# Gate table of the dense experts: 8-token broadcast operations replaced by three tensor_scalar operations a token, and 12 stores of 64 tokens for 24 of 32

## The chip, the core and the metric

The program runs on one core of a Trainium2 chip. The metric is the device time of one execution in microseconds (us). The core has five engines with queues of their own: TensorE (PE in the profile, its weight loads PEld), VectorE (DVE), ScalarE (ACT), GpSimd (POOL) and SyncE (SP), which here only issues transfers. They synchronise by counting semaphores.

## What is computed

One encoder layer over 1024 + 256 tokens of width 1024: gated linear attention and a Fourier branch, merged and layer-normed, then a channel mixer of product-key experts. The change lies in the channel mixer. Its core in the reference:

```python
qh = (xb @ w_pq).reshape(t, PEER_HEADS, 2, PEER_QDIM // 2)
s = jnp.einsum('thpc,hpkc->thpk', qh, peer_keys)
s_top, i_top = lax.top_k(s, PEER_TOPK)
cand = s_top[:, :, 0, :, None] + s_top[:, :, 1, None, :]
cand_idx = i_top[:, :, 0, :, None] * PEER_NKEYS + i_top[:, :, 1, None, :]
best, pos = lax.top_k(cand.reshape(...), PEER_TOPK)
idx = jnp.take_along_axis(cand_idx.reshape(...), pos, axis=-1)
g = jax.nn.softmax(best, axis=-1)          # 8 heads * 16 = 128 experts a token, out of 16384
a = gelu(einsum('td,ted->te', xb, peer_u[idx]))
out = einsum('te,ted->td', g * a, peer_v[idx])
```

An expert's number is i * 128 + j with i and j below 128. So the gates of one token are a 128 x 128 table G[j, i] that is the sum over the token's 128 picks of g * onehot_j * onehot_i.

## The kernel before

The stages run one behind the other, each a block that ends with all engines meeting: `project`, `gated_attention`, `fourier`, `merge`, `mix_norm` (the first layer norm, result h), `best_keys`, `best_pairs`, `dense_gates`, `experts`, `final_norm`. The 1280 tokens are TT = 10 tiles of 128. The first DT = 6 tiles (ND = 768 tokens) are "dense": all 16384 experts are computed for them on TensorE and weighted with the gate table. The last GT = 4 tiles are "fetched": their picked rows are gathered in `experts`.

`mix_norm` works a tile at a time. VectorE leaves h in `y` (two buffers); ScalarE copies it, for a fetched tile first to `h_nat` (L862), then scaled to `acc` (L863); TensorE transposes it and ScalarE and VectorE split the result into `h_hi` and `h_lo`.

`best_pairs` has VectorE as its busiest engine: a chain of top-16 searches and one-hot sums for each tile, linked by semaphores, that leaves `gij` (gate, i, j of the 128 picks, a token to a partition). For every tile TensorE transposes the three 128 x 128 parts (L1332), so that a pick stands on a partition and a token on a column; ScalarE copies them to `g_hi` (L1199) and `ij` (L1200), all float16; VectorE then makes the low part `g_lo` (L1303, function `g_low`). `g_low` of tile t - 1 stands at the head of tile t in VectorE's queue, and a last one behind tile 9. For a fetched tile VectorE also writes `soft` and `expert` (L1293, L1294).

`dense_gates` takes 768 tokens in bodies of BODY = 64 tokens, each of NO = 8 groups of OCT = 8 tokens. For a group VectorE makes, by four `tensor_tensor` operations over 128 x 1024 elements, where element (n, t) of a row lies at 8 n + t: `hot_i` (is i equal to n, L1404), `hot_j` (L1407), and `hot_g` for the high and low part of the gate (`hot_i` times the broadcast gate, L1409 and L1410). `hot_j` and `hot_g` have RING = 3 buffers; L1407 waits for TensorE to have finished the group three back. TensorE then does two matmuls a token (L1425, L1426), `hot_j` as weights and `hot_g` as the moving operand, 128 x 128 each, and reads both with a step of 8 elements. Four tokens fill a PSUM bank (a quad); ScalarE copies a quad to `out` (L1439), which has two halves of HALF_T = 32 tokens; SyncE stores each half to `gate_scratch` in memory (L1388), 24 transfers of 2 MB, whose contiguous pieces are 32 * 4 * 4 = 512 bytes. The stage ends when the last store has landed. The first body is written out, nine run in a loop of three rounds with TURNS = 3 bodies each, two more are written out. ScalarE copies `h_nat` to unused parts of `h_hi` and `h_lo` at the head of the stage (L1443), from where `experts` reads it.

`experts` loads a slice of `gate_scratch` for each of 32 groups of experts.

Of the kernel before, what the change touches and what calls it, by code (L numbers as in the profile page):

```python
# [32 lines left out]
P = 128  # L33
# [5 lines left out]
D = 1024  # L39
# [190 lines left out]
def gated_attention(nc, A, R):  # L230
# [3 lines left out]
    with ExitStack() as c:  # L234
# [129 lines left out]
        def _(dve):  # L364
# [84 lines left out]
            dve.wait_ge(consts, 16 * 5)  # L449
# [7 lines left out]
        def _(pe):  # L457
            pe.wait_ge(consts, 16 * 5)
# [338 lines left out]
def linker(dve, sem):  # L797

    chain = [0]

    def link(ins):
        chain[0] += 1
        ins.then_inc(sem, 1)
        dve.wait_ge(sem, chain[0])
    return link


def mix_norm(nc, A, R):


    with ExitStack() as c:
# [13 lines left out]
        consts, w_hi_ok, w_lo_ok, mm, ax_ok, y_ok, v_ok, sq_ok, h_ok, t_mm, acc_ok, hi_ok, lo_ok, dve_in = [  # L825
            sem("o_" + n) for n in "consts w_hi_ok w_lo_ok mm ax_ok y_ok v_ok sq_ok h_ok t_mm acc_ok hi_ok lo_ok dve_in".split()]
# [3 lines left out]
        def _(sp):  # L830
# [10 lines left out]
            for t in range(2, TT):  # L841
                sp.wait_ge(y_ok, t - 1)
                sp.dma_start(x[:, t % 2], A["x"][t]).then_inc(x_in[t % 2], 16)

        @block.scalar
        def _(act):
# [8 lines left out]
            for t in range(TT):  # L855
# [5 lines left out]
                if t >= DT:  # L861
                    act.activation(R.h_nat[:, t - DT], y[:, t % 2], ACT.Copy)  # L862
# [5 lines left out]
        def _(dve):  # L868
# [4 lines left out]
            link = linker(dve, dve_in)  # L873
            dve.wait_ge(consts, 48)
# [20 lines left out]
        def _(pe):  # L895
            pe.wait_ge(consts, 48)
# [215 lines left out]
def best_pairs(nc, A, R):  # L1112
# [6 lines left out]
    with ExitStack() as c:  # L1119
# [21 lines left out]
        s_g = sb("b_s_g", [P, D], f32)  # L1141

# [5 lines left out]
        consts, dve_in, dif_ok, exp_ok, gij_ok, t_mm, t_ev, g_lo_ok = [sem("b_" + n) for n in  # L1148
            "consts dve_in dif_ok exp_ok gij_ok t_mm t_ev g_lo_ok".split()]
# [5 lines left out]
        LOOPED = DT // 2  # L1155
        block = c.enter_context(nc.Block())
# [24 lines left out]
        def _(act):  # L1181
# [7 lines left out]
            def tile(t, s, peeled, _):  # L1189
# [3 lines left out]
                else:  # L1193
# [24 lines left out]
        def _(dve):  # L1218
# [9 lines left out]
            dve.wait_ge(consts, 32)  # L1228
# [4 lines left out]
            def tile(t, s, peeled, fetched):  # L1233
                count = [0]

                def link(ins):
                    count[0] += 1
                    ins.then_inc(dve_in, 1)
                    wait_apart(dve, dve_in, LINKS * t + count[0])
# [36 lines left out]
                if not (isinstance(t, int) and t == 0):  # L1276
                    wait_apart(dve, t_mm, t)
# [28 lines left out]
            g_low(TT - 1, (TT - 1) % 2)  # L1306

        @block.tensor
        def _(pe):
            pe.wait_ge(w_lo_ok, KW)  # L1310
            pe.wait_ge(p_lo_ok, 1)
            pe.wait_ge(consts, 32)

            def tile(t, s, peeled, _):
# [12 lines left out]
                last.then_inc(e_mm, 1)  # L1327
                pe.wait_ge(gij_ok, t + 1)
# [20 lines left out]
def dense_gates(nc, A, R):  # L1349
# [3 lines left out]
    with ExitStack() as c:  # L1353
        sb = lambda n, s, d: c.enter_context(nc.sbuf_tensor(n, s, d))
        sem = lambda n: R.stack.enter_context(nc.semaphore(n))
        OCT, RING, HALF_T, QUAD = 8, 3, 32, 4
        BODY = 2 * HALF_T
        row = sb("g_row", [P, NKEYS], f32)
        iota = sb("g_iota", [P, NKEYS, OCT], f16)
        hot_i, hot_j = sb("g_hot_i", [P, NKEYS, OCT], f16), sb("g_hot_j", [P, RING, NKEYS, OCT], f16)  # L1360
        hot_g = sb("g_hot_g", [P, RING, 2, NKEYS, OCT], f16)
        out = sb("g_out", [P, 2, N_GROUPS, HALF_T, I_GROUP], f32)
        ps = c.enter_context(nc.psum_tensor("g_ps", [P, 4, QUAD, NKEYS], f32))
        consts, hot_ok, i_ok, mm, ev = [sem("g_" + n) for n in "consts hot_ok i_ok mm ev".split()]
# [16 lines left out]
        def _(sp):  # L1381
            sp.dma_start(row[:], A["iota"].rearrange("(a n) -> a n", a=1).to_broadcast([P, NKEYS])).then_inc(consts, 16)

# [5 lines left out]
            for h in range(2):  # L1389
                sp.wait_ge(stored[h], 16 * (ND // BODY))  # L1390

        @block.vector
        def _(dve):
            dve.wait_ge(consts, 16)
            dve.tensor_copy(iota[:], row[:].rearrange("p (n a) -> p n a", a=1).to_broadcast([P, NKEYS, OCT])
                            ).then_inc(i_ok, 1)
            dve.wait_ge(i_ok, 1)
# [531 lines left out]
```

## Time and profile before

| | |
|---|---|
| median of 3 runs | 4618.02 us (4616.85 to 4623.83) |
| span of the profiled execution, first to last instruction | 4614.7 us |
| busy share of the span: PE / DVE / ACT / POOL | 82% / 73% / 28% / 21% |
| stage `best_pairs` | about 1566 to 1972 us |
| stage `dense_gates` | 1972 to 2348.7 us |
| stage `experts` | 2348.7 to about 4562 us |

A busy share is a mean over stages that have different limits, so the stages are read one by one. A duration in the profile goes from an instruction's start to its end, and the next instruction of the engine may start before that end; so what an instruction costs its engine is the distance of the starts. Times of a timeline row are its start from the begin of the span and its duration.

### The profile page before, as it was taken

The page shows a single profiled execution, that of the slowest core. Times are in us where ns is not written, and L with a number is a line of the kernel's source. Part 1 is how long each engine was busy: PE and PEld are TensorE (multiplying, and loading weights), DVE is VectorE, ACT ScalarE, POOL GpSimd, SP SyncE. Part 2 cuts the span into 40 slices and gives each one's busy share as a digit, 9 for nine tenths or more (in the row PEclk, how much of TensorE's full clock was granted, in tenths as well). Part 3 has the DMA queues.
Part 4 walks back from the last instruction along what each step waited for, and adds up shares of the span by engine and source line. Part 5 has one row for each costly group of instructions (what it writes and reads, how often), then busy time and mean ns, then how long its engine had stood idle before and what let it go on. Part 6 is the DMA issues. An engine that isn't in the chain of part 4 may idle for free. (4 is left out here: it accounts for less than half of the span.)

```text
span 4614.7 us, 58881 instructions
## 1 busy us (share of the span) xinstructions
PE 3770.5 (82%) x19550; PEld 2045.0 (44%) x19550; DVE 3353.4 (73%) x5560; ACT 1271.7 (28%) x2566; POOL 989.7 (21%) x1048
## 2 busy tenths in 40 slices
PE   7946667997899233389989999999999999999994
PEld 3525543553455111156644444444444445444442
DVE  1043341222589799976659999999999999999998
ACT  2132132222233111133333333333333323333321
POOL 0000000000000000000024434443444444444444
PEclk9966588998999567655579999999999999999997
DMA  2200012101110100034478898898888888888885
GB/s 87 82 3 0 0 79 101 42 14 64 43 41 26 58 0 0 0 108 134 142 252 327 327 335 316 330 341 320 322 338 330 325 334 331 332 335 330 326 321 191
DMA packets 234207, 852.35 MB, mean 185 GB/s; under 512 B 15952, under 2 KB 115088, under 8 KB 162704
## 3 DMA queue, kind: packets, MB, share of 16 engines
q0 software_dynamic: 73728, 536.90, 30.9%
q1 hardware_dynamic: 160400, 314.42, 19.6%
q8 instruction: 46, 0.75, 0.1%
q14 instruction: 33, 0.27, 0.0%
HBM read 790.45 MB, written 60.82 MB: 184 GB/s over the span
## 5 line engine op out<-in xcount | busy, mean ns | idle before, releaser
L69 PE MATMUL x_ps_v<-x_v_hi,x_w_hi 128*128 128x512 f16 x1536 | 605.8, 394 | 134.5 <-DVE x_w_lo L1648 73.9
L1547 POOL DMA_INDIRECT x_rows<-in_peer_uv,x_index x512 | 589.9, 1152 | 408.1 <-POOL x_index L1544 393.1
L1618 DVE SCALAR_TENSOR_TENSOR acc<-x_rows,x_share,acc 128x1024 f32<-128x1024 f32 x512 | 655.3, 1280 | 0.0
L1702 PE MATMUL x_ps_a<-h_hi,x_u_hi 128*128 128x256 f16 (+1 forms) x2048 | 620.2, 327 | 16.7 <-ACT x_u_hi L1560 16.7
L1703 PE MATMUL x_ps_a<-h_lo,x_u_hi 128*128 128x256 f16 (+1 forms) x2048 | 620.1, 327 | 0.0
L1544 POOL COPY x_index<-expert 128x1 uint32 (+1 forms) x512 | 337.8, 660 | 1260.9 <-DVE acc L1618 868.3
L70 PE MATMUL x_ps_v<-x_v_lo,x_w_hi 128*128 128x512 f16 x1536 | 603.6, 393 | 0.0
L71 PE MATMUL x_ps_v<-x_v_hi,x_w_lo 128*128 128x512 f16 x1536 | 602.2, 392 | 0.0
L1571 ACT ACTIVATE x_dots<-x_dots 128x1 f32<-128x1 f32 x512 | 103.9, 203 | 1333.7 <-DVE x_dots L1636 1333.7
L1208 POOL TENSOR_TENSOR b_hits_iota<-b_hits_iota,top_i 128x2048 f16<-128x2048 f16 x10 | 38.4, 3842 | 1917.8 <-DVE b_hits_iota L1274 1917.8
L1636 DVE CUSTOM_DVE_ANT_0 x_rows<-h_lo,x_rows 128x1024 f32<-128x1024 f32 x256 | 312.5, 1221 | 121.1 <-DMA x_rows<-in_peer_uv,x_index 120.4
L1707 PE MATMUL x_ps_a<-h_hi,x_u_lo 128*128 128x256 f16 (+1 forms) x2048 | 374.6, 326 | 0.0
L1425 PE MATMUL g_ps<-g_hot_g,g_hot_j 128*128 128x128 f16 x768 | 318.4, 415 | 7.6 <-DVE g_hot_g L1410 7.6
L1426 PE MATMUL g_ps<-g_hot_g,g_hot_j 128*128 128x128 f16 x768 | 318.6, 415 | 0.0
L1636 DVE CUSTOM_DVE_ANT_0 x_rows<-h_hi,x_rows 128x1024 f32<-128x1024 f32 x256 | 311.4, 1217 | 4.4 <-DMA x_rows<-in_peer_uv,x_index 4.2
L69 PEld LDWEIGHTS x_ps_v<-x_v_hi,x_w_hi 128*128 128x128 f16 x1536 | 154.4, 101 | 346.8 <-issue 100.9
L1702 PEld LDWEIGHTS x_ps_a<-h_hi,x_u_hi 128*128 128x128 f16 x2048 | 200.7, 98 | 154.4 <-ACT x_u_hi L1560 17.7
L1703 PEld LDWEIGHTS x_ps_a<-h_lo,x_u_hi 128*128 128x128 f16 x2048 | 200.7, 98 | 136.5 <-issue 1.7
L1707 PEld LDWEIGHTS x_ps_a<-h_hi,x_u_lo 128*128 128x128 f16 x2048 | 200.4, 98 | 132.4
L71 PEld LDWEIGHTS x_ps_v<-x_v_hi,x_w_lo 128*128 128x128 f16 x1536 | 155.0, 101 | 196.0 <-issue 26.0
L70 PEld LDWEIGHTS x_ps_v<-x_v_lo,x_w_hi 128*128 128x128 f16 x1536 | 154.7, 101 | 185.4 <-issue 21.9
L1672 DVE SCALAR_TENSOR_TENSOR acc<-x_ps_v,acc 128x1024 f32<-128x1024 f32 x192 | 233.7, 1217 | 2.2 <-PE x_ps_v L71 2.2
(279 smaller groups left out, 6747.9 us busy)
## 6 DMA issues: line engine op xcount, KB each, us to landing
x_u_st<-in_peer_u_t SPq DMA_DIRECT2D x128, 512.0 KB
x_v_st<-in_peer_v SPq DMA_DIRECT2D x128, 512.0 KB
gate_scratch<-g_out SPq DMA_DIRECT2D x24, 2048.0 KB, 8.7
x_gate<-gate_scratch SPq DMA_DIRECT2D x32, 1024.0 KB
x_gate<-gate_scratch SPq DMA_DIRECT2D x32, 512.0 KB, 4.2
m_w_st<-in_w_merge SPq DMA_DIRECT2D x8, 1536.0 KB, 6.4
k_w_st<-in_w_route SPq DMA_DIRECT2D x16, 576.0 KB, 3.7
x_rows<-in_peer_uv,x_index POOLq DMA_INDIRECT x512
```

What stands on the lines that cost most here:

```text
L69: pe.matmul(out, lhs_hi, rhs_hi, start=first, stop=False)
L70: pe.matmul(out, lhs_hi, rhs_lo, start=False, stop=False)
L71: return pe.matmul(out, lhs_lo, rhs_hi, start=False, stop=last)
L1425: pe.matmul(ps[:, q % 4, u], hot_j[:, s, :, t], hot_g[:, s, 0, :, t], start=True, stop=False)
L1426: last = pe.matmul(ps[:, q % 4, u], hot_j[:, s, :, t], hot_g[:, s, 1, :, t], start=False, stop=True)
L1544: pool.tensor_copy(index[:, m % RING:m % RING + 1], R.expert[:, tile, bass.ds(hk, 1)]).then_inc(index_ok, 1)
L1547: pool.indirect_dma_start(rows[:, m % RING], None, uv_all, bass.IndirectOffsetOnAxis(ap=index[:, m % RING:m % RING + 1], axis=0)).then_inc ...
L1618: dve.scalar_tensor_tensor(R.acc[:, DT + tile], rows[:, r, D:2 * D], share[:, s:s + 1], R.acc[:, DT + tile], ALU.mult, ALU.add).then_inc(v ...
L1636: dve.tensor_tensor_reduce(out=rows[:, k % RING, 0:D].rearrange("p (k c) -> p k c", k=KO), in0=h_rows(R, tile), in1=rows[:, k % RING, 0:D] ...
L1702: pe.matmul(out, u_hi[:, e, ko], R.h_hi[:, ko, t], start=ko == 0, stop=False)
L1703: pe.matmul(out, u_hi[:, e, ko], R.h_lo[:, ko, t], start=False, stop=False)
L1707: last = pe.matmul(out, u_lo[:, e, ko], R.h_hi[:, ko, t], start=False, stop=ko == KO - 1)
```

## The change

`dense_gates`: for each token VectorE does three `tensor_scalar` operations of 128 x 128 elements. The token's i, j and gate are [128, 1] operands, one value for each partition (in what follows: pointer operands): `hot_j` = (iota == j), `hot_g` high = (iota == i) * g_hi, `hot_g` low = (iota == i) * g_lo. `iota` is one row of 128 float16. A token's rows are contiguous, for VectorE and for TensorE. RING is 4, HALF_T 64, BODY 128, TURNS 1: six bodies, of which one is written out and five run in a loop. 12 stores of 4 MB with pieces of 1024 bytes.

Since pointer operands are float32 here, `ij`, `g_hi` and `g_lo` are float32 and hold the 768 dense tokens only. In `best_pairs` ScalarE therefore rounds the gate to float16 in a buffer `g_16` first and copies that to `g_hi` after `ij`; for the four fetched tiles the transposes, the ScalarE copies and `g_low` are left out.

`h_nat` is gone: SyncE stores the fetched tiles' h from `y` to memory in `mix_norm` and loads it into the parts of `h_hi` and `h_lo` in `dense_gates`. `consts` and `dve_in` semaphores are shared by the stages; that changes thresholds, no instruction.

```diff
@@ mix_norm
+            for t in range(DT, TT):
+                sp.wait_ge(h_ok, t + 1)
+                sp.dma_start(R.h_dram[t - DT], y[:, t % 2]).then_inc(h_out[t % 2], 16)
+            for s in range(2):
+                sp.wait_ge(h_out[s], 16 * GT // 2)
...
-                if t >= DT:
-                    act.activation(R.h_nat[:, t - DT], y[:, t % 2], ACT.Copy)
...
+                if t >= DT + 2:
+                    dve.wait_ge(h_out[t % 2], 16 * ((t - DT) // 2))
@@ best_pairs
+                if fetched:
+                    return
                 wait_apart(act, t_mm, t + 1)
-                act.activation(R.g_hi[:, bass.ds(t * P, P)], ps[:, s, 0:P], ACT.Copy, scale=GSCALE)
-                act.activation(R.ij[:, :, bass.ds(t * P, P)], ps[:, s, P:3 * P].rearrange("p (a b) -> p a b", a=2),
-                               ACT.Copy).then_inc(t_ev, 1)
+                act.activation(g_16[:], ps[:, s, 0:P], ACT.Copy, scale=GSCALE).then_inc(g_16_ok, 1)
+                act.activation(R.ij[:, :, bass.ds(t * P, P)], ps[:, s, P:3 * P].rearrange("p (a b) -> p a b", a=2), ACT.Copy)
+                wait_apart(act, g_16_ok, t + 1)
+                act.activation(R.g_hi[:, bass.ds(t * P, P)], g_16[:], ACT.Copy).then_inc(t_ev, 1)
...
-                if isinstance(t, int) and t == 0:
+                if isinstance(t, int) and (t == 0 or t > DT):
                     pass
                 else:
                     g_low(t - 1, 1 - s)
...
-            g_low(TT - 1, (TT - 1) % 2)
@@ dense_gates
-        OCT, RING, HALF_T, QUAD = 8, 3, 32, 4
+        OCT, RING, HALF_T, QUAD = 8, 4, 64, 4
...
-        TURNS = 3
+        TURNS = 1
...
+            for tile in range(GT):
+                sp.dma_start(h_rows(R, tile), R.h_dram[tile].rearrange("p (k c) -> p k c", k=KO)).then_inc(h_in, 16)
...
-                    toks = bass.ds(BODY * n + OCT * o, OCT)
-                    each = lambda ap: ap.rearrange("p (a t) -> p a t", a=1).to_broadcast([P, NKEYS, OCT])
-                    dve.tensor_tensor(hot_i[:], iota[:], each(R.ij[:, 0, toks]), ALU.is_equal).then_inc(i_ok, 1)
                     if not first or o >= RING:
                         dve.wait_ge(mm, 2 * (NO * n + o - RING + 1))
-                    dve.tensor_tensor(hot_j[:, s], iota[:], each(R.ij[:, 1, toks]), ALU.is_equal)
-                    dve.wait_ge(i_ok, NO * n + o + 2)
-                    dve.tensor_tensor(hot_g[:, s, 0], hot_i[:], each(R.g_hi[:, toks]), ALU.mult)
-                    dve.tensor_tensor(hot_g[:, s, 1], hot_i[:], each(R.g_lo[:, toks]), ALU.mult).then_inc(hot_ok, 1)
-                    dve.wait_ge(hot_ok, NO * n + o + 1)
+                    for u in range(OCT):
+                        tok = bass.ds(BODY * n + OCT * o + u, 1)
+                        dve.tensor_scalar(hot_j[:, s, u], iota[:], R.ij[:, 1, tok], None, ALU.is_equal)
+                        dve.tensor_scalar(hot_g[:, s, u, 0], iota[:], R.ij[:, 0, tok], R.g_hi[:, tok], ALU.is_equal, ALU.mult)
+                        last = dve.tensor_scalar(hot_g[:, s, u, 1], iota[:], R.ij[:, 0, tok], R.g_lo[:, tok],
+                                                 ALU.is_equal, ALU.mult)
+                    last.then_inc(hot_ok, 1)
...
-                        pe.matmul(ps[:, q % 4, u], hot_j[:, s, :, t], hot_g[:, s, 0, :, t], start=True, stop=False)
+                        pe.matmul(ps[:, q % 4, u], hot_j[:, s, t], hot_g[:, s, t, 0], start=True, stop=False)
...
-            for tile in range(GT):
-                act.activation(h_rows(R, tile), R.h_nat[:, tile].rearrange("p (k c) -> p k c", k=KO), ACT.Copy)
```

Line numbers of the changed kernel are about 16 higher in these stages. VectorE's queue in the loop of `dense_gates`, before (ISA and REGISTER_ALU are register instructions that work out an address or a threshold):

```order
715 L1404 TENSOR_TENSOR g_hot_i<-g_iota,ij 128x1024
716 L1406 ISA
717 L1407 ISA
718 L1407 TENSOR_TENSOR g_hot_j<-g_iota,ij 128x1024
719 L1408 REGISTER_ALU
720 L1409 REGISTER_ALU
721 L1409 TENSOR_TENSOR g_hot_g<-g_hot_i,g_hi 128x1024
722 L1410 REGISTER_ALU
723 L1410 TENSOR_TENSOR g_hot_g<-g_hot_i,g_lo 128x1024
```

and now:

```order
1063 L1423 ISA
1064 L1423 TENSOR_SCALAR g_hot_j<-g_iota,ij 128x128
1065 L1424 ISA
1066 L1424 TENSOR_SCALAR g_hot_g<-g_iota,ij,g_hi 128x128
1067 L1425 REGISTER_ALU
1068 L1425 TENSOR_SCALAR g_hot_g<-g_iota,ij,g_lo 128x128
```

Before, these rows serve eight tokens; now they serve one, with one register instruction ahead of each operation.

VectorE's queue from the end of `best_pairs` into `dense_gates`, before:

```order
675 L1293 COPY soft<-b_gij 128x128
676 L1294 SCALAR_TENSOR_TENSOR expert<-b_gij 128x128
677 L1303 SCALAR_TENSOR_TENSOR g_lo<-b_ps,g_hi 128x128
678 L1119 UNCONDITIONAL_BRANCH
679 L1392 UNCONDITIONAL_BRANCH
680 L1395 CAST g_iota<-g_row 128x1024
681 L1404 TENSOR_TENSOR g_hot_i<-g_iota,ij 128x1024
```

and now:

```order
672 L1304 COPY soft<-b_gij 128x128
673 L1305 SCALAR_TENSOR_TENSOR expert<-b_gij 128x128
674 L1121 UNCONDITIONAL_BRANCH
675 L1410 UNCONDITIONAL_BRANCH
676 L1413 CAST g_iota<-g_row 128x128
677 L1423 TENSOR_SCALAR g_hot_j<-g_iota,ij 128x128
```

The low part of the last tile is gone, and the cast covers 128 elements a partition where it covered 1024. In the first body, which is written out, no register instruction stands between the operations.

## Rows read from the trace of the kernel before

**Rows 1.** Windows: us, busy us (instructions) of PE, PEld, DVE, ACT, POOL; clock; DMA share; GB/s.
```profile
2100.00:2200.00 100.00, 100.00 (x428) 62.17 (x427) 68.78 (x107) 31.70 (x53) 0.00 (x0) 0.50 0.52 147
```

**Rows 2.** Waits from 1972 to 2345 us: us in total, times, longest.
```profile
DVE g_hot_j L1407 <- PE g_ps L1426: 93.0, 91, 1.1
```

**Rows 3.** Timeline, first operation of `dense_gates` on VectorE.
```profile
1976.03 0.69 DVE L1404 TENSOR_TENSOR g_hot_i<-g_iota,ij 128x1024 f16<-128x1024 f16 x1
```

**Rows 4.** Timeline, end of `dense_gates` and first transfer of `experts`.
```profile
2338.35 0.41 PE L1426 MATMUL g_ps<-g_hot_g,g_hot_j 128*128 128x128 f16 x1
...
2339.56 0.37 SPq L1388 DMA_DIRECT2D gate_scratch<-g_out  x1
2348.69 0.84 SPq L1501 DMA_DIRECT2D x_u_st<-in_peer_u_t  x2
```

**Rows 5.** VectorE groups by line and shape: output<-inputs, count | busy us, mean ns.
```profile
L1407 DVE TENSOR_TENSOR g_hot_j<-g_iota,ij 128x1024 f16<-128x1024 f16 x96 | 66.5, 693 | 93.0 <-PE g_ps L1426 93.0
...
L794 DVE TENSOR_TENSOR o_y<-o_y,o_shift 128x1024 f32<-128x1024 f32 x10 | 12.2, 1225 | 0.3
...
L792 DVE TENSOR_SCALAR o_y<-o_y,o_mv 128x1024 f32<-128x1024 f32 x10 | 8.1, 814 | 0.4
...
L1269 DVE TENSOR_SCALAR b_part<-b_pos 128x128 uint32<-128x128 uint32 x10 | 2.2, 220 | 0.0
...
L1395 DVE CAST g_iota<-g_row 128x1024 f16<-128x1024 f32 x1 | 0.7, 696 | 3.2 <-DMA g_row<-in_iota 3.2
...
L430 DVE SCALAR_TENSOR_TENSOR a_state<-a_state,a_cum,a_ps_d 128x128 f32<-128x128 f32 x44 | 15.3, 348 | 16.0 <-PE a_ps_d L505 14.3
...
L1303 DVE SCALAR_TENSOR_TENSOR g_lo<-b_ps,g_hi 128x128 f16<-128x128 f32 x6 | 1.8, 292 | 9.1 <-ACT ij L1200 9.1
```

**Rows 6.** Timeline in `experts`, three VectorE operations one behind the other.
```profile
3004.81 1.28 DVE L1618 SCALAR_TENSOR_TENSOR acc<-x_rows,x_share,acc 128x1024 f32<-128x1024 f32 x1
3006.01 1.22 DVE L1667 SCALAR_TENSOR_TENSOR x_v_lo<-x_v_st,x_v_hi 128x1024 f16<-128x1024 f32 x1
3007.14 1.09 DVE L1659 TENSOR_TENSOR x_w<-x_g_act,x_gate 128x512 f32<-128x512 f32 x1
```

**Rows 7.** Timeline in `best_pairs`, two short VectorE instructions.
```profile
1945.85 0.09 DVE L1262 MATCH_VALUE_LOAD b_pos<-b_best,b_cand 128x8 f32 x1
1945.93 0.42 DVE L1262 FIND_INDEX8 b_pos<-b_best,b_cand 128x8 uint32<-128x256 f32 x1
```

**Rows 8.** Instructions of line 1404: ns least/median/most; DVEq is VectorE's sequencer.
```profile
L1404 DVEq FUSED_REGOPS  x69: 57/57/82, 2003.3 to 2265.8; - x69
```

**Rows 9.** Timeline in `best_keys`, 128x128 matmuls on contiguous operands.
```profile
1504.90 0.31 PE L71 MATMUL k_ps_s<-k_k_hi,k_q_lo 128*128 128x128 f16 x1
1505.01 0.31 PE L69 MATMUL k_ps_s<-k_k_hi,k_q_hi 128*128 128x128 f16 x1
```

**Rows 10.** Transfers: count, KB each, median us from issue to landing.
```profile
gate_scratch<-g_out SPq DMA_DIRECT2D x24, 2048.0 KB, 8.7
...
out<-acc SPq DMA_DIRECT2D x10, 512.0 KB, 2.6
...
x_hi_scratch<-p_x_hi SPq DMA_DIRECT2D x1, 2560.0 KB, 10.0
```

**Rows 11.** Waits from 1566 to 1972 us, then the timeline at the end of `best_pairs`.
```profile
DVE g_lo L1303 <- ACT ij L1200: 16.9, 10, 2.0
...
1970.14 0.29 DVE L1294 SCALAR_TENSOR_TENSOR expert<-b_gij 128x128 uint32<-128x128 f32 x1
...
1971.30 0.38 ACT L1200 ACTIVATE ij<-b_ps 128x256 f16<-128x256 f32 x1
...
1971.78 0.29 DVE L1303 SCALAR_TENSOR_TENSOR g_lo<-b_ps,g_hi 128x128 f16<-128x128 f32 x1 [1.36 <-ACT ij L1200]
```

**Rows 12.** Timeline, tail of `mix_norm`: last tile's copy to `h_nat`, last VectorE operation.
```profile
1243.25 1.06 ACT L862 ACTIVATE h_nat<-o_y 128x1024 f32<-128x1024 f32 x1 [3.60 <-DVE o_y L794]
...
1246.33 1.22 DVE L878 TENSOR_TENSOR h_lo<-o_ps_t,h_hi 128x1024 f16<-128x1024 f32 x1 [1.98 <-ACT h_hi L865]
```

More of the change, by code:

```diff
@@ L259, in gated_attention @@
         flat_x = ps_x[:].rearrange("p a b -> p (a b)")
-        consts, z_mm, z_ok, soft_ok, cum_ok, e_ok, gated = [sem("a_" + n) for n in
-            "consts z_mm z_ok soft_ok cum_ok e_ok gated".split()]
+        z_mm, z_ok, soft_ok, cum_ok, e_ok, gated = [sem("a_" + n) for n in
+            "z_mm z_ok soft_ok cum_ok e_ok gated".split()]
         kt_mm, kt_ev, s_mm, s_ev, d_mm, st_ok, o_mm, o_ev = [sem("a_" + n) for n in
             "kt_mm kt_ev s_mm s_ev d_mm st_ok o_mm o_ev".split()]
-        ms_mm, rms_ok, rec_ok, o_res, o_hi_ok, o_lo_ok, silu_ok, made, act_in, dve_in = [sem("a_" + n) for n in
-            "ms_mm rms_ok rec_ok o_res o_hi_ok o_lo_ok silu_ok made act_in dve_in".split()]
+        ms_mm, rms_ok, rec_ok, o_res, o_hi_ok, o_lo_ok, silu_ok, made, act_in = [sem("a_" + n) for n in
+            "ms_mm rms_ok rec_ok o_res o_hi_ok o_lo_ok silu_ok made act_in".split()]
+        consts, consts_all, dve_in = R.consts, R.consts_in + 16 * 5, R.dve_in
+        R.consts_in = consts_all
         UNITS = [(pr, dr) for pr in range(PAIRS) for dr in range(2)]
@@ L1147, in best_pairs @@
         ps_p = c.enter_context(nc.psum_tensor("b_ps_p", [P, D], f32))
[L1148 to L1149 removed]
+        dif_ok, exp_ok, gij_ok, t_mm, t_ev, g_lo_ok = [sem("b_" + n) for n in
+            "dif_ok exp_ok gij_ok t_mm t_ev g_lo_ok".split()]
+        g_16_ok = sem("b_g_16_ok")
         iota_ok, hits_ok, picked_ok = sem("b_iota_ok"), sem("b_hits_ok"), sem("b_picked_ok")
@@ L1155, in best_pairs @@
         LOOPED = DT // 2
+        consts, consts_all = R.consts, R.consts_in + 16 * 2
+        R.consts_in = consts_all
+        linked, dve_in = R.dve_links, R.dve_in
+        R.dve_links += LINKS * TT
         block = c.enter_context(nc.Block())
@@ L1187, in _, with tile @@
                     act.activation(p_hi[:], p_st, ACT.Copy).then_inc(p_hi_ok, 1)
-            def tile(t, s, peeled, _):
+            def tile(t, s, peeled, fetched):
                 wait_apart(act, e_mm, t + 1)
@@ L1311, in _, with tile @@
             pe.wait_ge(p_lo_ok, 1)
-            pe.wait_ge(consts, 32)
-            def tile(t, s, peeled, _):
+            pe.wait_ge(consts, consts_all)
+            def tile(t, s, peeled, fetched):
                 if not peeled:
@@ L1355, in dense_gates @@
         sem = lambda n: R.stack.enter_context(nc.semaphore(n))
-        OCT, RING, HALF_T, QUAD = 8, 3, 32, 4
+        OCT, RING, HALF_T, QUAD = 8, 4, 64, 4
         BODY = 2 * HALF_T
         row = sb("g_row", [P, NKEYS], f32)
-        iota = sb("g_iota", [P, NKEYS, OCT], f16)
-        hot_i, hot_j = sb("g_hot_i", [P, NKEYS, OCT], f16), sb("g_hot_j", [P, RING, NKEYS, OCT], f16)
-        hot_g = sb("g_hot_g", [P, RING, 2, NKEYS, OCT], f16)
+        iota = sb("g_iota", [P, NKEYS], f16)
+        hot_j = sb("g_hot_j", [P, RING, OCT, NKEYS], f16)
+        hot_g = sb("g_hot_g", [P, RING, OCT, 2, NKEYS], f16)
         out = sb("g_out", [P, 2, N_GROUPS, HALF_T, I_GROUP], f32)
         ps = c.enter_context(nc.psum_tensor("g_ps", [P, 4, QUAD, NKEYS], f32))
-        consts, hot_ok, i_ok, mm, ev = [sem("g_" + n) for n in "consts hot_ok i_ok mm ev".split()]
+        iota_ok, hot_ok, mm, ev = [sem("g_" + n) for n in "iota_ok hot_ok mm ev".split()]
         stored = [sem("g_stored0"), sem("g_stored1")]
+        h_in = sem("g_h_in")
+        consts, consts_all = R.consts, R.consts_in + 16
+        R.consts_in = consts_all
         block = c.enter_context(nc.Block())
         NQ, NO = BODY // QUAD, BODY // OCT
-        TURNS = 3
+        TURNS = 1
         LOOP = (ND // BODY - 1) // TURNS
@@ L1390, in _ @@
                 sp.wait_ge(stored[h], 16 * (ND // BODY))
+            sp.wait_ge(h_in, 16 * GT)
         @block.vector
         def _(dve):
[L1394 to L1397, printed above, removed]
+            dve.wait_ge(consts, consts_all)
+            dve.tensor_copy(iota[:], row[:]).then_inc(iota_ok, 1)
+            dve.wait_ge(iota_ok, 1)
             def body(n, turn, first):
@@ L1424, in body @@
                         t = QUAD * (q % 2) + u
-                        pe.matmul(ps[:, q % 4, u], hot_j[:, s, :, t], hot_g[:, s, 0, :, t], start=True, stop=False)
-                        last = pe.matmul(ps[:, q % 4, u], hot_j[:, s, :, t], hot_g[:, s, 1, :, t], start=False, stop=True)
+                        pe.matmul(ps[:, q % 4, u], hot_j[:, s, t], hot_g[:, s, t, 0], start=True, stop=False)
+                        last = pe.matmul(ps[:, q % 4, u], hot_j[:, s, t], hot_g[:, s, t, 1], start=False, stop=True)
                     last.then_inc(mm, 1)
@@ L1742, in final_norm @@
         stats, mv = sb("n_stats", [P, 2, 2, 6], f32), sb("n_mv", [P, 2, 4], f32)
-        consts, v_ok, sq_ok, scaled, y_ok, dve_in, stored = [sem("n_" + n) for n in
-            "consts v_ok sq_ok scaled y_ok dve_in stored".split()]
+        v_ok, sq_ok, scaled, y_ok, stored = [sem("n_" + n) for n in
+            "v_ok sq_ok scaled y_ok stored".split()]
+        consts, consts_all = R.consts, R.consts_in + 16 * 2
+        R.consts_in = consts_all
         block = c.enter_context(nc.Block())
@@ L1826, in build @@
             R.expert, R.soft = right("expert", [P, GT, P], u32), right("soft", [P, GT, P], f32)
-            rows = ExitStack()
-            R.h_nat = rows.enter_context(nc.sbuf_tensor("h_nat", [P, GT, D], f32, side="right"))
             mix_norm(nc, A, R)
@@ L1839, in build @@
                 dense_gates(nc, A, R)
-            rows.close()
             experts(nc, A, R)
```

56 lines of the change are left out of this document (30 added, 26 removed).

## The prediction, made blind

> **What bounds the kernel now.** The change touches three stages that follow one another, each closed by all engines, so what a stage gains or loses goes to the end one for one. The table of windows comes first: in a stretch of 100 us inside `dense_gates` TensorE is busy for all 100, VectorE for 68.8, ScalarE for 31.7, the transfers take 0.52 of their engines' time, and TensorE's granted clock is 0.50, the lower level of 1.2 GHz [rows 1]. 428 matmuls in 100 us are one in 0.234 us, 16 of them, for eight tokens, 3.74 us. The waits agree: VectorE waits 91 times for a ring buffer that TensorE still reads, 93.0 us in all [rows 2]. So TensorE sets the pace, with 0.467 us a token, and 96 groups make the 362.3 us between the first VectorE operation and the last matmul [rows 3, 4]. After that come 1.2 us to the issue of the last store, and 9.1 us until its landing lets `experts` start [rows 4]. VectorE needs only some 2.7 us a group now; the question is what it needs afterwards.
>
> **TensorE.** Its operands become contiguous. In `best_keys` matmuls of this size with contiguous operands start 0.11 us apart (1504.90 and 1505.01, in a stretch at clock 0.50, where their durations are 0.31) [rows 9]. 16 of them are 1.8 us a group, at the clock that the stage has now. TensorE then no longer sets the pace, unless VectorE takes less than 1.8 us a group.
>
> **VectorE, the new operations.** No row shows a float16 tensor_scalar with pointer operands, so I build it from parts.
> - Base: a tensor_scalar of 128 x 128 elements of 32 bits, no pointer operand, takes 220 ns [rows 5]. That is an operation that already takes two elements a cycle: 1024 elements of 32 bits take 1225 ns with two tensor inputs (L794) and 696 with one (L1395).
> - Float16: with two tensor inputs 1024 elements take 693 ns where 32 bits take 1225 (L1407, L794) [rows 5], a halving of the streamed part. The new operations have one tensor input and float16 on both sides. The streamed part of the 220 ns follows from L1395 and L1269: (696 - 220) / 896 = 0.53 ns an element, 68 ns for 128. If both halvings hold together it becomes 34, so 186 ns. If only one holds, the 220 stay. I take 186, since each halving has its own row; the other 34 ns an operation are the upper end.
> - Pointer operands: L430, with one, takes 348 ns, L1303, the same operation and size without one, 292: 56 ns. L792, a tensor_scalar with two, takes 814 ns, L1395, one input and no pointer, 696 at the same size: 118 ns [rows 5]. So `hot_j` takes 186 + 56 = 242 ns, either half of `hot_g` 186 + 118 = 304 ns.
> - Distance of starts: an operation gives way before its end. L1618 lasts 1.28 us and the next starts after 1.20; L1667 lasts 1.22 and the next starts after 1.13 [rows 6]. I take 0.083 us less than the duration. L1618 has a pointer operand, L1667 none, and the starts show 1.20 against 1.13: the price of the pointer isn't hidden behind the previous operation, though nothing held the queue there.
> - A token: 159 + 221 + 221 = 601 ns; 768 tokens: 461.6 us. A group of eight is 4.81 us, against 3.74 now: VectorE becomes the bound of the stage, and TensorE waits.
>
> The Trainium skill (VectorE: DVE Perf Modes, The perf-mode tier table) gives tensor_scalar on float16 in SBUF four elements a cycle, which is the 186 ns; no row here shows both halvings at once. The same page (The TRN2 errata) says that fixed costs are paid by each instruction and recommends operations of 512 elements or more; this change goes from 1024 to 128, and the rows say why that matters.
>
> **What hides behind VectorE.** Register instructions: one stands ahead of each operation in the loop, 57 ns each [rows 8], and short instructions can be issued 0.08 us apart [rows 7]. 3 x (57 + 80) = 0.41 us a token is below 0.601 and the sequencer works ahead; without that cover, every 0.1 us a token above 0.601 would cost 64 us over the 640 looped tokens. ScalarE has a quad of 0.6 us every 2.4 us. A store of 4 MB has 64 tokens, 38.5 us, to land, and needs about 15. The waits for a ring buffer end early, since TensorE is done about 3 us before the next group. Lost at the five returns of the loop: under 3 us, left out of the sum.
>
> **Sum for `dense_gates`.** From the first operation to the issue of the last store: 461.6 for VectorE, then TensorE's 16 matmuls, 1.8, then the 1.2 of [rows 4] = 464.6, where it is 363.5 now (1976.03 to 2339.56): +101.1. The last store: 2 MB land in 8.7 us, 2.5 MB in 10.0 [rows 10], so 2.6 us a MB or more for what is added; at most it doubles. Between +5.2 and +8.7 I take +6.3, nearer to the rate row. The first cast shrinks from 696 to about 230 ns: -0.5. Together **+106.9 us**.
>
> **`best_pairs`.** Four `g_low` go (behind tiles 6 to 9). The ten now wait 16.9 us for ScalarE, 1.7 each; the last stands from 1970.43 (end of L1294) to 1972.07 [rows 11], 1.64 us. 4 x 1.65 = -6.6. Six remain, whose release now comes a ScalarE copy later: from nothing to the 0.38 us of the copy in [rows 11], I take 0.3: +1.8. VectorE is the bound there, so the net counts: **-4.8 us**. TensorE's and ScalarE's work that goes was beside it.
>
> **`mix_norm`.** ScalarE loses four copies of 1.06 us. At the tail the last copy stands beside TensorE's transposes, which release the rest, so it gives nothing back. Added are four stores of 512 KB behind the last loads in SyncE's queue; the last is issued at about 1243.3 and lands in about 2.6 us [rows 10], 1245.9, before VectorE's end at 1247.55 [rows 12]. VectorE's new wait (tiles 8 and 9) is for stores one tile old. Zero; a gain or a loss of 1 us goes into the range. The loads of h in `dense_gates` (4 x 512 KB) run in its first microseconds, ahead of any gate store, and ScalarE's four copies there were beside the first group. Zero.
>
> **Forecast.** +106.9 - 4.8 = +102.1 us. The profiled execution's span of 4614.7 becomes 4716.8; the median of the runs lies 3.3 above that span, which gives **4720.1 us**, 2.2% slower.
>
> **Rivals.**
> - *Only one halving.* 34 ns x 2304 operations = +78: 4798 us. For it: no row shows both. Against: two separate rows.
> - *The second pointer operand is read beside the first* (hot_g 159 ns): 2 x 62 ns x 768 = -95: 4625 us. Against: L792's 118 ns is twice L430's 56.
> - *Pointer reads are hidden, the other side.* In a row of independent short operations the engine could fetch the pointers of the next while the last one drains. Then a token is 3 x 103 = 0.31 us on the engine and up to 0.41 on the sequencer in the loop: 640 x 0.41 + 128 x 0.31 = 302 us in place of 461.6, so 4560 us, 1.3% faster, down to 4500 if the register work is hidden too. It decides from a token price of 0.601 us less 102.1 us / 768, 0.468 us: nearly half of the 292 ns that the pointers cost a token would have to vanish. For it: [rows 5] are measured behind waits. Against: [rows 6], where nothing held. The Trainium skill's cycle table (VectorE: DVE Perf Modes, The TRN2 errata) counts 58 cycles plus the stream for an SBUF operation, and no term for a pointer; by it this rival would be the forecast. The 56 and 118 ns of [rows 5] contradict it for the durations.
> - *The sequencer is the slower one*, with register instruction and pointer operation at over 0.2 us each: 4800 us and above.
>
> **How the numbers follow.** The sum 0.72 (4690 to 4760 on its own), one halving 0.10, pointers in parallel 0.05, hidden 0.09, slow sequencer or worse 0.04. The range runs from 4655 to 4805: it holds the first two and leaves out the rest. A measurement of this kernel can tell about 0.2% from no change. Faster 0.09 (the hidden case), same 0.02 (the upper edge of the parallel case), slower 0.89.
>
> **What the profile after would show.** Right: in `dense_gates` VectorE busy throughout, tensor_scalar groups of about 242 ns (one pointer) and 304 (two), starts 0.16 and 0.22 apart, TensorE waiting for `hot_g`, matmuls 0.11 apart, ScalarE's quads in pairs every 4.81 us, stores landing in 14 to 17 us, the stage about 107 us longer. Wrong: tensor_scalar starts about 0.10 apart, or gaps on VectorE filled by its sequencer, or TensorE still without a pause.

## The result, and the profile of the changed kernel

The changed kernel takes **4731.52 us** (median of 4 runs, 4730.66 to 4733.44), the kernel before, run beside it, 4617.44 us (4606.21 to 4623.83): 2.5% slower, ratio 1.0246 with a 95% interval of 1.0228 to 1.0263. The profiled execution took 4731.85 us, with a span of 4730.0.

The table of windows for the same stretch as [rows 1], with its columns (us, busy us and count of PE, PEld, DVE, ACT, POOL; clock; DMA share; GB/s):

```profile
2100.00:2200.00 100.00, 37.76 (x320) 32.49 (x320) 99.20 (x490) 23.89 (x40) 0.00 (x0) 0.50 0.29 96
```

TensorE was busy for all 100 us, now for 37.8, and it does 320 matmuls instead of 428. VectorE went from 68.8 to 99.2: it now sets the pace of the stage. The waits between 1972 and 2460 us say it again; the row in [rows 2], VectorE waiting for TensorE, has no successor, and the only waits left in front of its operations are "issue" (nothing that the profile shows), at the four returns of the loop from one round to the next:

```profile
ACT g_out L1455 <- PE g_ps L1442: 382.9, 192, 30.0
PE g_ps L1441 <- DVE g_hot_g L1425: 335.8, 96, 48.8
DVE g_hot_j L1423 <- issue: 3.2, 4, 0.9
```

The first token in the timeline (start, us, engine, line, operation), with the end of `best_pairs` and the cast ahead of it; it answers to [rows 3] and to the first timeline row of [rows 11]:

```profile
1966.32 0.28 DVE L1305 SCALAR_TENSOR_TENSOR expert<-b_gij 128x128 uint32<-128x128 f32 x1
1966.86 0.33 SPq L1397 DMA_DIRECT2D g_row<-in_iota  x1
...
1970.07 0.23 DVE L1413 CAST g_iota<-g_row 128x128 f16<-128x128 f32 x1 [3.47 <-DMA g_row<-in_iota]
1970.34 0.25 DVE L1423 TENSOR_SCALAR g_hot_j<-g_iota,ij 128x128 f16<-128x128 f16 x1
1970.51 0.31 DVE L1424 TENSOR_SCALAR g_hot_g<-g_iota,ij,g_hi 128x128 f16<-128x128 f16 x1
1970.73 0.31 DVE L1425 TENSOR_SCALAR g_hot_g<-g_iota,ij,g_lo 128x128 f16<-128x128 f16 x1
1970.95 0.25 DVE L1423 TENSOR_SCALAR g_hot_j<-g_iota,ij 128x128 f16<-128x128 f16 x1
```

Starts are 0.17, 0.22 and 0.22 us apart, 0.61 a token. This is the written-out body, with no register instructions in it; the last token of the loop takes as long, so these are hidden. The instructions of lines 1423 to 1425 (ns least/median/most, first and last start), and the register instruction ahead of L1424:

```profile
L1423 DVE TENSOR_SCALAR g_hot_j<-g_iota,ij x768: 236/249/274, 1970.3 to 2440.6; 128x128 f16<-128x128 f16 x192
L1424 DVE TENSOR_SCALAR g_hot_g<-g_iota,ij,g_hi x768: 297/308/334, 1970.5 to 2440.8; 128x128 f16<-128x128 f16 x192
L1424 DVEq FUSED_REGOPS  x640: 65/75/82, 2046.3 to 2438.5; - x160
L1425 DVE TENSOR_SCALAR g_hot_g<-g_iota,ij,g_lo x768: 297/309/334, 1970.7 to 2441.0; 128x128 f16<-128x128 f16 x192
```

The end of the stage in the timeline, beside [rows 4]: last operation of VectorE, last matmul, issue of the last store, first transfer of `experts`. The row behind it is the store in the list of transfers, beside [rows 10]:

```profile
2441.01 0.32 DVE L1425 TENSOR_SCALAR g_hot_g<-g_iota,ij,g_lo 128x128 f16<-128x128 f16 x1
...
2442.96 0.31 PE L1442 MATMUL g_ps<-g_hot_g,g_hot_j 128*128 128x128 f16 x1
...
2444.08 0.37 SPq L1405 DMA_DIRECT2D gate_scratch<-g_out  x1
2458.06 0.83 SPq L1515 DMA_DIRECT2D x_u_st<-in_peer_u_t  x2
```

```profile
gate_scratch<-g_out SPq DMA_DIRECT2D x12, 4096.0 KB, 13.8
```

From the first operation to the issue of the last store it is 473.7 us (1970.34 to 2444.08) where it was 363.5, and from there to `experts` 14.0 where it was 9.1. By stages of the two traces, each counted from its first transfer to that of the next, `dense_gates` grew from 376.3 to 491.2 us (+114.9) and `best_pairs` shrank from 441.7 to 435.6 (-6.1; counted so it begins at 1530.6 us, and not at the 1566 given ahead of the prediction, where its work on the tiles starts). The stages ahead add +0.6, `experts` +5.2, `final_norm` +0.7. Together +115.3, the difference of the spans.

### The profile page after: what moved, and what is told of

It is laid out like the page before. It is cut to its first block and busy times, and to the rows that moved or that the text cites. A ratio compares the mean times of both kernels' runs of the same rounds, so it can differ in the third digit from the quotient of the medians.

```text
span 4730.0 us, 62305 instructions
## 1 busy us (share of the span) xinstructions
PE 3597.9 (76%) x19538; PEld 1978.2 (42%) x19538; DVE 3571.6 (76%) x7476; ACT 1265.1 (27%) x2556; POOL 980.4 (21%) x1048
## 5 line engine op out<-in xcount | busy, mean ns | idle before, releaser
L1561 POOL DMA_INDIRECT x_rows<-in_peer_uv,x_index x512 | 579.5, 1132 | 408.1 <-POOL x_index L1558 393.1
L1441 PE MATMUL g_ps<-g_hot_g,g_hot_j 128*128 128x128 f16 x768 | 170.7, 310 | 335.8 <-DVE g_hot_g L1425 335.8
L69 PEld LDWEIGHTS x_ps_v<-x_v_hi,x_w_hi 128*128 128x128 f16 x1536 | 154.7, 101 | 350.1 <-issue 103.9
L1441 PEld LDWEIGHTS g_ps<-g_hot_g,g_hot_j 128*128 128x128 f16 x768 | 109.5, 145 | 361.4 <-DVE g_hot_g L1425 316.0
L1425 DVE TENSOR_SCALAR g_hot_g<-g_iota,ij,g_lo 128x128 f16<-128x128 f16 x768 | 238.4, 310 | 0.0
L1424 DVE TENSOR_SCALAR g_hot_g<-g_iota,ij,g_hi 128x128 f16<-128x128 f16 x768 | 238.2, 310 | 0.0
## 6 DMA issues: line engine op xcount, KB each, us to landing
gate_scratch<-g_out SPq DMA_DIRECT2D x12, 4096.0 KB, 13.8
```

The lines of the kernel that those rows point to most:

```text
L69: pe.matmul(out, lhs_hi, rhs_hi, start=first, stop=False)
L1425: last = dve.tensor_scalar(hot_g[:, s, u, 1], iota[:], R.ij[:, 0, tok], R.g_lo[:, tok], ALU.is_equal, ALU.mult)
L1441: pe.matmul(ps[:, q % 4, u], hot_j[:, s, t], hot_g[:, s, t, 0], start=True, stop=False)
L1561: pool.indirect_dma_start(rows[:, m % RING], None, uv_all, bass.IndirectOffsetOnAxis(ap=index[:, m % RING:m % RING + 1], axis=0)).then_inc ...
```

## The experiments

The first theory is the prediction's: on VectorE each pointer operand costs about 60 ns an instruction, in the distance of the starts too, and that times 5 pointers times 768 tokens, some 230 us, is more than the change loses: without it the change would win. The second, that TensorE was slow before because of its step of 8 elements, and not because of its clock. If both hold, a kernel that shortens the step and keeps the large operations on VectorE must beat both.

### No pointer operand, and one

```diff
-                        dve.tensor_scalar(hot_j[:, s, u], iota[:], R.ij[:, 1, tok], None, ALU.is_equal)
+                        dve.tensor_scalar(hot_j[:, s, u], iota[:], 5.0, None, ALU.is_equal)
-                        dve.tensor_scalar(hot_g[:, s, u, 0], iota[:], R.ij[:, 0, tok], R.g_hi[:, tok], ALU.is_equal, ALU.mult)
+                        dve.tensor_scalar(hot_g[:, s, u, 0], iota[:], 5.0, 0.5, ALU.is_equal, ALU.mult)
```

and the same for the low part, with 0.25 for the gate. 

> The changed kernel with constants in place of every pointer operand in dense_gates: the gate table no longer depends on the tokens, so the output is another; the operations, sizes and stores stay. Theory (a pointer operand costs VectorE about 59 ns, in the distance of the starts too): 193 ns an operation, starts about 0.107 us apart, 0.32 us a token, 2.57 us a group where it is 4.87, TensorE's 16 matmuls need 1.8 us and stay hidden; dense_gates 225 us shorter, total about 4506 us. Rival (short operations have a fixed price, pointers are read meanwhile): 0.22 us an operation stays, total 4731. Rival (VectorE's sequencer sets the pace with its register instructions): these go too here, so it also says shorter and is told apart by the run with one pointer operand.

The second kernel keeps the pointers to i and j and makes only the gate a constant. 

> The changed kernel with a constant in place of the gate in both hot_g operations, so that each of the three operations has one pointer operand (the gate's value is left out, the output is another). Theory of the pointer price: all three last about 249 ns with starts 0.162 us apart, 0.487 us a token, dense_gates 0.122 x 768 = 94 us shorter, about 4637 us. Fixed price: 4731. Sequencer as the bound: a register instruction still stands ahead of two of the three operations, so it would save at most a third of the price of a token's register work, under 40 us.

Measured: 4502.25 us without a pointer operand and 4647.82 with one in each operation (one run each, the kernel before beside them 4622.79). Three operations of the first in the timeline, then three of the second:

```profile
2050.04 0.18 DVE L1425 TENSOR_SCALAR g_hot_g<-g_iota 128x128 f16<-128x128 f16 x1
2050.14 0.18 DVE L1423 TENSOR_SCALAR g_hot_j<-g_iota 128x128 f16<-128x128 f16 x1
2050.24 0.18 DVE L1424 TENSOR_SCALAR g_hot_g<-g_iota 128x128 f16<-128x128 f16 x1
```

```profile
2050.04 0.25 DVE L1423 TENSOR_SCALAR g_hot_j<-g_iota,ij 128x128 f16<-128x128 f16 x1
2050.20 0.25 DVE L1424 TENSOR_SCALAR g_hot_g<-g_iota,ij 128x128 f16<-128x128 f16 x1
2050.37 0.25 DVE L1425 TENSOR_SCALAR g_hot_g<-g_iota,ij 128x128 f16<-128x128 f16 x1
```

Starts are 0.102 us apart without, 0.163 with one pointer operand, and in the changed kernel 0.223 with two; the means of the groups are 184, 248 and 310 ns. So the first costs 61 ns and the second 60, in the distance of the starts, in a queue of independent operations with nothing held. The second arithmetic step of `hot_g` costs nothing: without pointers and with one, the operations of L1424 and L1425 start as close together as that of L1423, which has one step. The rivals "hidden" and "second read beside the first" fall. Five pointers a token are 0.303 us of 0.609, 233 us over 768 tokens. The stage without them is 227.5 us shorter than in the changed kernel (263.7 for 491.2; its four returns of the loop cost 4.4 us more), and the whole run 229 us. So the new form without its pointers would be 112.6 us faster than the stage before, and the pointers turn that into 114.9 us slower.

The one-pointer run came out 11 us above its expectation. Its stage is 90.8 us shorter than in the changed kernel where 94 were expected, 1.9 us of the difference at the returns of the loop; 7.4 us more are `experts`, which took 2226.0 us for 2218.6 and which the edit doesn't touch. Single runs scatter by that much, so the stage is the better measure.

### One halving or both

```diff
-        iota = sb("g_iota", [P, NKEYS], f16)
+        iota = sb("g_iota", [P, NKEYS], f32)
```

> The changed kernel with iota in float32 instead of float16, nothing else; results are the same. Theory (the 16-bit halving and the one-input halving both hold in the changed kernel, and this takes the first away): every operation 34 ns longer, 0.711 us a token, dense_gates 78 us longer, about 4810 us. Rival (only one halving held, the rest is a larger fixed price): no change, 4731.

Measured: 4799.47 us. The group of L1425 with the float32 input (count | busy us, mean ns), beside 310 in the changed kernel:

```profile
L1425 DVE TENSOR_SCALAR g_hot_g<-g_iota,ij,g_lo 128x128 f16<-128x128 f32 x768 | 265.2, 345 | 0.0
```

The difference is 35 ns an operation, 33 in the distance of the starts, of the size of the 34 that the prediction read from [rows 5]. The stage is 75.5 us longer (566.7 for 491.2) where 78 were expected; the whole run stayed 10 us under its expectation, since `experts` took 9.7 us less in it, again without being touched. So the float16 halving is there, and since the 184 ns without pointers are the 186 of both halvings, the changed kernel had both.

### 24 stores again

```diff
-        OCT, RING, HALF_T, QUAD = 8, 4, 64, 4
+        OCT, RING, HALF_T, QUAD = 8, 4, 32, 4
```

> The changed kernel with 24 stores of 32 tokens (HALF_T 32, BODY 64) again. The last store lands earlier, 8.7 us in place of 13.8: -5 us. The loop then has ten returns where the changed kernel has four that cost VectorE 3.2 us: +5 us. Theory that the two cancel: 4731 us, the same within 0.2%, and the store half of the change is worth nothing either way. Rival: longer pieces of 1024 bytes spare the transfers something that is late elsewhere, then the time is above 4736 us. Rival: returns of the loop cost nothing more with a shorter body, then 4726 us.

The changed kernel was run again beside it. 

> The changed kernel again, beside the run with 24 stores on the same chip, so that the two can be compared: 4731 us.

Measured: 4728.79 us (4724.22 to 4733.31) with 24 stores, 4733.65 us (4727.26 to 4735.22) with 12, against 4622.65 for the kernel before; ratios 1.0233 (1.0216 to 1.025) and 1.0245 (1.0228 to 1.0262). The intervals overlap, and `dense_gates` takes 491.8 and 491.4 us in the two traces. With 24 stores the transfers and what stood in front of L1423 are:

```profile
gate_scratch<-g_out SPq DMA_DIRECT2D x24, 2048.0 KB, 8.9
```

```profile
L1423 DVE TENSOR_SCALAR g_hot_j<-g_iota,ij 128x128 f16<-128x128 f16 x768 | 190.8, 248 | 8.1 <-issue 8.0
```

The last store lands 4.9 us earlier (8.9 for 13.8), and ten returns of the loop cost 8.0 us where four cost 3.2. The two cancel; the halved number of stores gives nothing in either direction that these runs can tell.

### The step of TensorE's operands

In the next kernels VectorE does the work of the kernel before. Three of them change the layout or the address that TensorE reads. Tokens in pairs, so that TensorE's step is 2 elements:

```diff
-        hot_g = sb("g_hot_g", [P, RING, 2, NKEYS, OCT], f16)
+        hot_g = sb("g_hot_g", [P, RING, 2, OCT // RUN, NKEYS, RUN], f16)
...
-                        pe.matmul(ps[:, q % 4, u], hot_j[:, s, :, t], hot_g[:, s, 0, :, t], start=True, stop=False)
+                        pe.matmul(ps[:, q % 4, u], hot_j[:, s, t // RUN, :, t % RUN], hot_g[:, s, 0, t // RUN, :, t % RUN], start=True, stop=False)
```

with RUN = 2, and `iota`, `hot_i` and `hot_j` in the same layout. 

> The kernel before with another order of the eight tokens in hot_i, hot_j, hot_g and iota: element (n, t) lies at 256 (t / 2) + 2 n + t mod 2, so VectorE's four operations keep 1024 elements and TensorE reads with a step of 2 elements where it was 8. Theory (TensorE's 0.234 us a matmul in the kernel before is the price of a wide step, and goes with it): matmuls 0.107 to 0.11 us apart, VectorE becomes the bound at about 2.7 us a group with its operations still 0.69 us, dense_gates 96 x 1.05 = 100 us shorter, about 4517 us, faster than both kernels. Rival A (any step but 1 costs TensorE the same): 4617, no change. Rival B (VectorE loses its rate on runs of 2): operations of 1.2 us, 4.6 us a group, dense_gates 80 us longer, about 4700.

The same with RUN = 4. 

> The kernel before with tokens kept in runs of four instead of eight: the tables are [2, 128, 4], so TensorE reads with a step of 4 elements (8 bytes) where it was 8, and with a step of 2 in the run with pairs. VectorE's operations have the same size. Theory that TensorE's price grows with the step: a matmul is one in 0.16 us or so, between the 0.107 us of the pairs and the 0.234 us of step 8; 16 of them are 2.6 us, as much as VectorE's group of 2.64 us, and the time is 4510 to 4525 us. Rival, a threshold below or at 8 bytes: 0.234 us as before, 4620 us. Rival, a threshold above 8 bytes: 0.107 us, and the 4508 us of the pairs, with TensorE waiting for hot_g as much as there (73.7 us between 1972 and 2240).

Then one operand at a time, in the layout of the kernel before (shown for the weights):

```diff
-                        pe.matmul(ps[:, q % 4, u], hot_j[:, s, :, t], hot_g[:, s, 0, :, t], start=True, stop=False)
+                        pe.matmul(ps[:, q % 4, u], hot_j[:, s].rearrange("p n t -> p (n t)")[:, t * NKEYS:(t + 1) * NKEYS], hot_g[:, s, 0, :, t], start=True, stop=False)
```

> The kernel before, but TensorE takes as weights 128 contiguous elements of hot_j instead of every eighth one, with the moving operand as before. The gate table is wrong by that; VectorE's work is the same. Theory that the step of the moving operand sets TensorE's pace (the loads of weights run beside the matmuls: 62 us busy of 100 before): no change, 0.234 us a matmul, 4620 us. Rival, the weights set it: 0.107 us a matmul, VectorE becomes the bound with its group of 2.64 us, 4508 us. If both cost something: between the two.

> The mirror of the run with contiguous weights: the moving operand is 128 contiguous elements of hot_g, the weights keep their step of 8. The gate table is wrong by that. Theory (moving operand sets the pace): 0.107 us a matmul, VectorE bound, 4508 us. Rival (weights): no change, 0.234 us, 4620 us.

| kernel | moving step | weights step | us a matmul | `dense_gates`, us | time, us | ratio to before |
|---|---|---|---|---|---|---|
| before | 8 | 8 | 0.234 | 376.3 | 4623 | 1 |
| weights contiguous | 8 | 1 | 0.227 | 364.4 | 4620.93 (one run) | |
| moving operand contiguous | 1 | 8 | 0.107 | 267.7 | 4511.94 (one run) | |
| runs of 4 | 4 | 4 | 0.118 | 267.9 | 4511.27 | 0.9764 (0.9739 to 0.9788) |
| pairs | 2 | 2 | 0.107 | 267.0 | 4507.76 | 0.9766 (0.9745 to 0.9786) |

The distances are read from the timeline of TensorE; two rows with contiguous weights, two with a contiguous moving operand, and two with runs of 4:

```profile
2101.65 0.41 PE L1425 MATMUL g_ps<-g_hot_g,g_hot_j 128*128 128x128 f16 x1
2101.88 0.41 PE L1426 MATMUL g_ps<-g_hot_g,g_hot_j 128*128 128x128 f16 x1
```

```profile
2102.60 0.31 PE L1426 MATMUL g_ps<-g_hot_g,g_hot_j 128*128 128x128 f16 x1
2102.70 0.31 PE L1425 MATMUL g_ps<-g_hot_g,g_hot_j 128*128 128x128 f16 x1
```

```profile
2101.84 0.30 PE L1426 MATMUL g_ps<-g_hot_g,g_hot_j 128*128 128x128 f16 x1
2101.96 0.30 PE L1427 MATMUL g_ps<-g_hot_g,g_hot_j 128*128 128x128 f16 x1
```

The windows from 2050 to 2150 us with contiguous weights, with a contiguous moving operand and of the pairs, in this order:

```profile
2050.00:2150.00 100.00, 100.00 (x443) 54.29 (x442) 70.98 (x110) 33.10 (x56) 0.00 (x0) 0.50 0.50 143
```

```profile
2050.00:2150.00 100.00, 72.02 (x599) 62.63 (x597) 93.74 (x151) 45.44 (x76) 0.00 (x0) 0.50 0.68 193
```

```profile
2050.00:2150.00 100.00, 70.48 (x599) 60.64 (x599) 93.63 (x151) 44.80 (x75) 0.00 (x0) 0.50 0.69 195
```

The granted clock is 0.50 in all three, as in [rows 1], so the clock is not the difference. The moving operand's step is: contiguous weights alone leave TensorE busy for all 100 us, a contiguous moving operand alone frees it, and a step of 4 costs only a tenth more than a step of 2. The weights' step of 8 costs 7 ns a matmul beside a moving operand at 8, 12 us of the stage, and nothing beside a contiguous one. My expectation for the step of 4, 0.16 us, was too high; in time it made no difference, as VectorE is the bound there. For the pairs the stage was expected to be 100 us shorter and is 109: a group went from 3.77 to 2.63 us, where 1.05 had been taken.

### The best version

To the kernel with the pairs this adds a second buffer for `hot_i` and, as in the changed kernel, leaves out the fetched tiles' tables in `best_pairs` (not in this cut):

```diff
-                    dve.tensor_tensor(hot_i[:], iota[:], each(R.ij[:, 0, toks]), ALU.is_equal).then_inc(i_ok, 1)
+                    if not first or o >= 2:
+                        dve.wait_ge(hot_ok, NO * n + o - 1)
+                    dve.tensor_tensor(hot_i[:, o % 2], iota[:], each(R.ij[:, 0, toks]), ALU.is_equal).then_inc(i_ok, 1)
...
-                    dve.wait_ge(hot_ok, NO * n + o + 1)
```

> The kernel before with tokens in pairs, plus two things: the part of the change in best_pairs that leaves out the transposes, copies and g_low of the four fetched tiles (with float16 tables, so without the extra copy), and a second buffer for hot_i, so that VectorE no longer waits at the end of each group for its own last operation. In the run with pairs that wait makes 0.835 us of the last distance of starts instead of 0.605, so a group becomes 4 x 0.605 = 2.42 us instead of 2.64, 96 groups give 21 us. best_pairs gives 6 us, as in the changed kernel. Expected: 4507.8 - 21 - 6 = 4481 us. Rival: the ring buffers are released too late for the shorter group (TensorE needs 1.7 us of the 2.42), then VectorE waits for TensorE and the time stays near 4500. Rival for best_pairs: the 6 us came from something else than the left-out g_low, then 4487.

Measured: 4481.99 us (4479.75 to 4484.44), ratio to before 0.9696 (0.9672 to 0.972). One group in the timeline of the pairs, up to the next group's first operation, with the self-wait in front of it, then the same in the best version:

```profile
2098.93 0.69 DVE L1405 TENSOR_TENSOR g_hot_i<-g_iota,ij 128x1024 f16<-128x1024 f16 x1
...
2101.58 0.69 DVE L1405 TENSOR_TENSOR g_hot_i<-g_iota,ij 128x1024 f16<-128x1024 f16 x1 [0.16 <-DVE g_hot_g L1411]
```

```profile
2099.14 0.68 DVE L1410 TENSOR_TENSOR g_hot_i<-g_iota,ij 128x1024 f16<-128x1024 f16 x1
...
2101.55 0.68 DVE L1410 TENSOR_TENSOR g_hot_i<-g_iota,ij 128x1024 f16<-128x1024 f16 x1
```

```profile
2050.00:2150.00 100.00, 70.08 (x665) 60.02 (x663) 100.00 (x167) 48.94 (x84) 0.00 (x0) 0.63 0.78 220
```

A group went from 2.65 to 2.41 us and VectorE has no gap left. TensorE's granted clock was 0.63 in this stretch, so part of it ran at 2.4 GHz; as VectorE is busy throughout, that doesn't set the time. `dense_gates` takes 246.3 us (267.0 with the pairs alone, 376.3 before) and `best_pairs` 434.9 (441.8 in the kernel with the pairs), so the part of the change that leaves out the fetched tiles' tables gives 6.9 us by itself.

## Why the prediction came out as it did

The mechanism was right: TensorE is freed, VectorE becomes the bound, and its five pointer operands a token cost more than the step did. It was 11.4 us too low (4720.1 for 4731.5): 8.0 of these are `dense_gates`, 5.2 `experts`, 1.3 the other stages, less 1.3 for `best_pairs` and 1.8 for the step from the span to the median. Step by step:

- **Base of 186 ns with both halvings**: 184 measured. Right.
- **Pointers, 56 and 118 ns**: 65 and 125 in the durations, 61 and 121 in the distance of the starts. This is the mis-sized term. A token is 0.6085 us from start to start, not 0.601: +5.8 us over 768. The rows taken for it, L430 against L1303 and L792 against L1395 [rows 5], are pairs that differ in more than the pointer, and it showed by 7 to 9 ns.
- **Register instructions hidden**: right. At 57, 75 and 40 ns they stay far below the token.
- **Returns of the loop, "under 3 us", left out**: 3.2 us of waits, 3.5 in the distances of the starts, at four returns and not five. A term that was known should have been in the sum.
- **TensorE's 1.8 us and ScalarE behind it**: 3.07 us from the last VectorE start to the issue of the store (2441.01 to 2444.08), 2.85 without the 0.22 that this last operation has in the token's price, where the prediction had 3.0. First operation to store: 473.7 for 464.6, all of it from the two items above.
- **Last store, +6.3**: +4.9. The lower end, +5.2, was the nearer one: 2 MB more took 5.1 us (8.7 to 13.8), the rate of [rows 10] without any surplus.
- **Cast, -0.5**: it is shorter, 0.23 us, but the load of `row` ahead of it took 3.5 us in place of 3.2, and -0.2 is left.
- **`best_pairs`, -4.8**: -6.1. The dropped `g_low` were sized right: the best version leaves out the same four without adding a copy, and its stage is 6.9 us shorter, 1.7 each for the 1.65 taken. The added copy was priced too high. The six tiles that remain wait 12.3 us in the changed kernel; the same six, up to 1812 us, waited 11.4 in the kernel before:

```profile
DVE g_lo L1314 <- ACT g_hi L1212: 12.3, 6, 2.1
```

```profile
DVE g_lo L1303 <- ACT ij L1200: 11.4, 6, 2.0
```

  The 1.7 each of [rows 11] is a mean over these (1.9) and the four fetched tiles (1.4). So the copy costs 0.15 us a tile where 0.3 was taken, and -6.9 + 0.9 gives -6.0 of the -6.1.
- **`mix_norm`, nothing**: it ends at 1249.1 us in place of 1247.8, but began 2.8 later; its own length went from 154.7 to 153.1, and it is 152.9 with the pairs, where `mix_norm` is as before. Nothing that can be told from the scatter.
- **`experts`, not named**: +5.2 us. Over all the profiled executions of this study its length is 2208.9 to 2226.0 us, both ends in kernels with the changed `best_pairs`, 2213.3 to 2222.0 in those with the old one, and 2218.6 and 2216.4 in two executions of the same changed kernel. I take it for scatter; what moves it wasn't tried.
- **3.3 us around the span**: 1.85 for the profiled execution here, 1.5 from its span to the median. The 3.3 was the median of the runs less the span of the profiled execution, which, by that 1.85, was itself some 1.5 us faster than the median, so it mixed two things.

## What to carry to other kernels

Count the pointer operands of short VectorE operations: an operation of 128 float16 elements costs its queue 0.10 us without one, 0.16 with one and 0.22 with two, so the one-instruction form of `(iota == i) * g` pays more for its two scalars (0.12 us) than for all the rest. When an engine's matmuls are slower than others of their size at the same clock, look at the step of the moving operand, and shorten it only as far as is needed: keeping tokens in pairs left VectorE its operations of 1024 elements and took TensorE off the path. What was left was a wait of an engine for its own last operation, 0.2 us in 2.65, which a second buffer removed.

## What the runs showed of the hardware

- A pointer operand of VectorE is not overlapped with the operation before it: 61 ns for the first and 60 for the second, in the distance of the starts. The Trainium skill (VectorE: DVE Perf Modes, The TRN2 errata) counts 58 cycles and the stream for an operation out of SBUF; by its clock of 0.96 GHz and the four elements a cycle of the same page's perf-mode tier table that is an estimate of 94 ns for 128 elements. From start to start the trace agrees within a tenth where there is no pointer operand (102 ns) and is far off with one or two (163, 223); the durations are 184, 248 and 310 ns.
- A matmul of 128 x 128 with float16 operands at the granted clock 0.50 takes 0.107 us with the moving operand at a step of 1 or 2 elements, 0.118 at 4 and 0.234 (0.227 with contiguous weights) at 8. The step of the weights costs almost nothing: at 8 it is still 0.107 beside a contiguous moving operand. The Trainium skill (SBUF — State Buffer, Door 1: The DMA port swizzle) speaks of lines of 16 bytes that want two hits each, which fits (a step of 4 has two in a line, one of 8 has one); that eight elements of 16 bits can be stepped over for free, as it also says, these runs contradict for the moving operand.
- Two halvings of VectorE's streamed part, one for a single tensor input and one for 16 bits, hold together: the operation without pointers takes 184 ns, where 220 were read with 32 bits [rows 5], and 35 ns for 128 elements come back when the input is float32.
- The same [128, 128] operations pay for each return of the hardware loop: four returns cost VectorE 3.2 us of waits in the changed kernel, ten 8.0 us with the shorter body (24 stores).
